# Expert weights of a two-layer decoder in one transfer an expert, sums behind their own down product, other tails

### What does this kernel compute?

```python
def hierarchical_moe(h, w_group, b_group, w_expert, b_expert, w1, w3, w2):
    ...
    def expert_block(args):
        xb, e = args
        return (jax.nn.silu(xb @ w1[e]) * (xb @ w3[e])) @ w2[e]
    y_disp = lax.map(expert_block, (x_disp.reshape(n_blocks, MOE_BLOCK, dm), blk_expert))
    ...
    out = jnp.zeros((n_tok, dm), h.dtype).at[tok_sorted].add(
        g_sorted[:, None].astype(h.dtype) * y_disp[dest])
```

### What does the change do?

Up and down weights of an expert lie side by side in one array and go to one slot of 24 KB a partition by one transfer; there are seven such slots, in as much memory as before. A slot is loaded again when its expert's down product is done. Experts 7 to 10 of a layer are loaded in two parts, each when the slot's part is free; experts 60 and 61 have their up weights ahead of the down halves. The up product of a pass waits for whole experts. Sums follow the down product of their own pass. The products that keep the clock up ahead of the last pass stay in layer 1 alone, and the branch for overflowing experts moves behind the last pass in layer 1.

```diff
-        UP_SLOT = [t % 7 if t < UP_LAST else (t - UP_LAST) % 6 for t in range(NE)]
+        SLOT = [t % 7 for t in range(NE - 8)] + [0, 1, 2, 4] + [3, 5, 0, 1]
+        PARTED = (7, 8, 9, 10)
+        ENDING = (NE - 4, NE - 3)
         HALVED = (NE - 2, NE - 1)
...
             for r, t in strip_slots(q):
-                if t not in HALVED:
-                    TE.wait_ge(s_w13[UP_SLOT[t]], 16 * up_turn(l, t))
-            if q == NP - 1:
+                if whole(t):
+                    TE.wait_ge(s_wt[SLOT[t]], 16 * turn(l, t))
+                elif t not in HALVED:
+                    TE.wait_ge(s_wu[t], 16 * (l + 1))
+            if q == NP - 1 and l:
                 keep_clock(4, 0)
...
                 te_up(n)
                 if q == 0:
                     places_tensor(l)
-                if 0 < q < NP - 1:
-                    if q - 1 not in DIRECT:
-                        te_combine(n - 1)
-                    te_rows(n + 1)
                 te_hidden(n)
                 te_down(n)
                 if q == 0:
+                    te_combine(n)
                     te_rows(n + 1)
-                if q in DIRECT:
+                elif q < NP - 1:
+                    te_rows(n + 1)
                     te_combine(n)
                 if q == NP - 1:
                     te_last(l)
-                if q == NP - 2:
+                if q == EXTRA_AT[l]:
                     extra_tensor(l, overflow(TE, l))
...
+        def part_load(t, l, e, lo, hi, s):
+            src = a["p_w"][l][bass.ds(e, 1), :, lo:hi].rearrange("a p n -> (a p) n")
+            nc.sync.dma_start(slots[SLOT[t]][:, lo:hi], src).then_inc(s, 16)
+
+        def whole_load(l, t, e):
+            part_load(t, l, e, 0, EW, s_wt[SLOT[t]])
...
+            def whole_loads(todo):
                 for t, e in todo:
...
+                    SP.wait_ge(s_dn, 2 * (NP * l + PASS_AT[before(t)]) + 2)
+                    whole_load(l, t, e)
+
+            early = experts(1) + experts(2) + experts(3)
+            SP.wait_ge(s_up, NP * l + 1)
+            for t, e in early[0:4]:
+                up_load(t, l, e, s_wu[t])
+            SP.wait_ge(s_dn, 2 * NP * l + 2)
+            for t, e in early[0:4]:
+                down_load(t, l, e, s_wd[t])
+            whole_loads(early[4:])
+            for q in range(4, NP - 1):
+                whole_loads(experts(q))
+            todo = experts(NP - 1)
+            for t, e in todo[0:2]:
+                SP.wait_ge(s_dn, 2 * (NP * l + PASS_AT[before(t)]) + 2)
+                up_load(t, l, e, s_wu[t])
+            SP.wait_ge(s_up, NP * l + NP - 1)
+            for kh in range(2):
+                for t, e in todo[2:4]:
+                    up_half_load(t, l, e, kh, s_uh[l][kh])
+            for nh in range(2):
+                for i, (t, e) in enumerate(todo):
+                    if i == 2 and nh == 0:
+                        SP.wait_ge(s_dn, 2 * (NP * l + NP - 1))
+                    down_half_load(t, l, e, nh, s_wl[l][nh])
...
+        EXTRA_AT = (NP - 2, NP - 1)
```

More of the change, by code:

```diff
@@ L45 @@
 RING = 4
+EW = KC * 2 * DE + FC * D
 def strips(block):
@@ L108, in hybrid_decoder @@
         x = sb("x", [P, TC, D])
-        rega = sb("region_a", [P, TC * D])
         regb = sb("region_b", [P, KC * T])
-        wbuf = sb("wbuf", [P, 2 * KC * 512])
-        spare = sb("spare", [P, 2 * D])
+        low = sb("low", [P, 3 * EW])
+        wbuf, rega, extra, spare = low[:, 0:8192], low[:, 8192:12288], low[:, 12288:16384], low[:, 16384:18432]
         gain = spare[:, 0:D]
         con = sb("con", [P, C_END])
-        extra = sb("extra", [P, 4096])
         smalls = sb("smalls", [P, 936])
@@ L1299, in hybrid_decoder @@
         rbias = sb("rbias", [P, 72])
-        R, R2 = spare[:, D:2 * D], scr[:, 0:1024]
+        R, R2 = wbuf[:, 6144:7168], scr[:, 0:1024]
         t8e = R2[:, 192:224].rearrange("p (c g) -> p c g", c=TC)
@@ L1349, in hybrid_decoder, with whole, before @@
         xyo = regb[0:XR, 3072:4096]
[L1351 to L1357, removed]
-        UP_SLOT = [t % 7 if t < UP_LAST else (t - UP_LAST) % 6 for t in range(NE)]
+        slots = [ring[b][:, :, :].rearrange("p a n -> p (a n)") for b in range(RING)]
+        slots += [low[:, 0:EW], low[:, 2 * EW:3 * EW], low[:, EW:2 * EW]]
+        w13 = [v[:, 0:4096] for v in slots]
+        w2 = [v[:, 4096:EW] for v in slots]
+        SLOT = [t % 7 for t in range(NE - 8)] + [0, 1, 2, 4] + [3, 5, 0, 1]
+        PARTED = (7, 8, 9, 10)
+        ENDING = (NE - 4, NE - 3)
         HALVED = (NE - 2, NE - 1)
-        UP_TURNS = [UP_SLOT[:NE - 2].count(b) for b in range(7)]
+        SPILL = (2, 4)
+        def whole(t):
+            return t not in PARTED + ENDING + HALVED
         def turn(l, t):
[L1364 to L1372, removed]
+            mine = [u for u in range(NE) if whole(u) and SLOT[u] == SLOT[t]]
+            return len(mine) * l + mine.index(t) + 1
+        def before(t):
+            return max(u for u in range(t) if SLOT[u] == SLOT[t])
         def strip_slots(q):
@@ L1399, in hybrid_decoder @@
         s_ostep = [sem(f"s_ostep{l}") for l in range(2)]
-        s_w13 = [sem(f"s_w13{b}") for b in range(len(w13))]
+        s_wt = [sem(f"s_wt{b}") for b in range(len(slots))]
+        s_wu = {t: sem(f"s_wu{t}") for t in PARTED + ENDING}
+        s_wd = {t: sem(f"s_wd{t}") for t in PARTED}
         s_uh = [[sem(f"s_uh{l}{kh}") for kh in range(2)] for l in range(2)]
         s_hb = [sem(f"s_hb{l}") for l in range(2)]
-        s_w2 = [sem(f"s_w2{b}") for b in range(SLOTS)]
-        s_gate, s_gate4 = sem("s_gate"), sem("s_gate4")
+        s_gate, s_gate2, s_gate4 = sem("s_gate"), sem("s_gate2"), sem("s_gate4")
         def keep_clock(n, bank=7):
@@ L1645, in hybrid_decoder @@
         SUMS = (3, 4, 6, 7)
-        DIRECT = (NP - 3, NP - 2)
         def gather(n):
@@ L1690, in te_up @@
                 for r, t in strip_slots(q):
-                    last = TE.matmul(ps[r, 2, :], xtr[:, k, r], up_weights(UP_SLOT[t], k),
+                    last = TE.matmul(ps[r, 2, :], xtr[:, k, r], up_weights(SLOT[t], k),
                                      start=k == 0, stop=k == KC - 1)
@@ L1707, in te_down @@
                 for r, t in strip_slots(q):
-                    TE.wait_ge(s_w2[t % SLOTS], 16 * turn(l, t))
+                    if t in PARTED:
+                        TE.wait_ge(s_wd[t], 16 * (l + 1))
             if n:
@@ L1719, in down_half @@
                 for r, t in strip_slots(q):
-                    last = TE.matmul(ps[r, 6 + nh, :], hidT[:, f, r], w2[t % SLOTS][:, at:at + 512],
+                    last = TE.matmul(ps[r, 6 + nh, :], hidT[:, f, r], w2[SLOT[t]][:, at:at + 512],
                                      start=f == 0, stop=f == FC - 1)
@@ L1807, in moe_scalar @@
                 gate(n)
-                if 0 < q < NP - 1:
+                yout(n)
+                if q < NP - 1:
                     rows(n + 1)
[L1810 to L1813, removed]
+                if q == EXTRA_AT[l]:
                     extra_scalar(l, overflow(S, l))
@@ L1862, in moe_vector @@
                 n = NP * l + q
-                if q == NP - 1:
+                if q:
                     pick(n)
@@ L1867, in moe_vector @@
                     index_vector(l)
[L1868 to L1871, removed]
                 hidden(n)
@@ L1876, in moe_vector @@
                 if q == 0:
+                    pick(n)
+                    all_added(n)
                     rows(n + 1)
-                if q < NP - 1:
-                    pick(n)
-                if q == 0:
                     extra_places(l)
+                elif q < NP - 1:
+                    rows(n + 1)
+                    all_added(n)
                 if q == 1:
                     extra_counts(l)
-                if q in DIRECT:
-                    all_added(n)
                 if q == NP - 1:
                     last_added()
-                if q == NP - 2:
+                if q == EXTRA_AT[l]:
                     extra_vector(l, overflow(V, l))
@@ L1892, in moe_vector, with up_load, down_load, up_half_load @@
                 raw_rates()
[L1894 to L1918, removed]
+        def part_load(t, l, e, lo, hi, s):
[3 more added lines that the diff above has]
+            part_load(t, l, e, 0, EW, s_wt[SLOT[t]])
+        def up_load(t, l, e, s):
+            part_load(t, l, e, 0, 4096, s)
+        def down_load(t, l, e, s):
+            part_load(t, l, e, 4096, EW, s)
+        def up_half_load(t, l, e, kh, s):
+            part_load(t, l, e, 2048 * kh, 2048 * (kh + 1), s)
+        def down_half_load(t, l, e, nh, s):
+            part_load(t, l, e, 4096 + D * nh, 4096 + D * (nh + 1), s)
         def moe_sync(l):
@@ L1923, in moe_sync, with experts @@
             SP.wait_ge(s_h, TC * (RANK[2 * l + 1] + 1))
-            down_load(l, 3)
+            whole_load(l, 5, 5)
             SP.wait_ge(s_fr, 2 * l + 2)
             SP.wait_ge(s_hst, 64 * l + 64)
-            up_load(l, 6)
+            whole_load(l, 6, 6)
```

(38 more changed lines are left out.)

### What did one profiled run look like?

The page is one execution under the profiler, slowest core; times in us unless marked ns, Lnnn a source line. Parts: engine busy times, 40 slices in busy tenths (PEclk is TensorE's granted clock), DMA queues, the critical chain, the costliest instruction groups (busy, mean ns, idle before and its releaser), DMA issues.

```text
span 1436.5 us, 16657 instructions
## 1 busy us (share of the span) xinstructions
PE 1218.6 (85%) x6416; PEld 557.6 (39%) x6416; DVE 606.9 (42%) x1195; ACT 255.8 (18%) x515; POOL 73.2 (5%) x75
## 2 busy tenths in 40 slices
PE   6989999796875886877999999997996867877887
PEld 5556445332322332322464566462332322322232
DVE  7999026353332232333216585153642232232243
ACT  5245112000000000000246653111000000000000
POOL 2013001000000000000000000000000000000000
PEclk9999999899998898999999999998998988988999
DMA  5100928999999999999501114458999999999996
GB/s 233 58 1 31 375 117 324 404 425 423 425 424 422 425 424 420 426 424 394 234 11 49 63 70 189 192 234 346 425 424 424 424 425 424 424 422 424 419 397 251
DMA packets 49314, 447.07 MB, mean 311 GB/s; under 512 B 8359, under 2 KB 8503, under 8 KB 15440
## 3 DMA queue, kind: packets, MB, share of 16 engines
q1 hardware_dynamic: 41184, 428.53, 71.7%
q0 software_dynamic: 6032, 11.09, 2.2%
q10 hardware_dynamic: 2016, 6.34, 1.1%
HBM read 449.49 MB, written 6.29 MB: 317 GB/s over the span
## 4 chain that ended last, share of the span: by engine, by line
PE 50%; DMA 39%; DVE 7%; issue 2%; ACT 1%; SPq 1%; DVEq 0%; POOLq 0%; ACTq 0%
DMA ring<-in_p_w 21%; PE ps L1691 18%; DMA region_a<-in_p_w 15%; PE ps L1046 4%; PE ps L938 3%; PE ps L1731 2%; PE ps L958 2%; PE ps L369 2%; PE ps L962 2%; PE ps L445 2%; PE ps L485 2%; PE ps L1720 2%; DMA region_b<-hrow,blkidx 2%; PE ps L1032 1%; PE ps L1003 1%
## 5 line engine op out<-in xcount | busy, mean ns | idle before, releaser
L1691 PE MATMUL ps<-ring,region_b 128*32 128x512 f32 (+1 forms) x1216 | 298.4, 665 | 77.8 <-DMA ring<-in_p_w 43.9
L1731 PE MATMUL ps<-region_b 128*128 128x512 f32 x544 | 242.6, 599 | 2.8 <-ACT region_b L1802 2.8
L1820 DVE TENSOR_TENSOR x<-ps,x 128x512 f32<-128x512 f32 x272 | 188.0, 691 | 55.1 <-PE ps L1731 51.7
L1691 PE MATMUL ps<-wbuf,region_b 128*32 128x512 f32 x288 | 159.2, 716 | 59.4 <-DMA ring<-in_p_w 58.1
L1831 DVE TENSOR_TENSOR scr<-scr,ps 128x256 f32<-128x256 f32 x36 | 15.2, 421 | 443.4 <-ACT scr L1795 443.4
L1691 PEld LDWEIGHTS ps<-ring,region_b 128*32 128x32 f32 (+1 forms) x1216 | 76.9, 127 | 224.4 <-issue 223.4
L1691 PE MATMUL ps<-extra,region_b 128*32 128x512 f32 x288 | 159.2, 716 | 0.0
L1731 PEld LDWEIGHTS ps<-region_b 128*128 128x128 f32 x544 | 100.8, 190 | 145.0 <-issue 138.6
L1691 PE MATMUL ps<-region_a,region_b 128*32 128x512 f32 x256 | 144.9, 731 | 0.0
L1720 PE MATMUL ps<-ring,scr 128*32 128x512 f32 x592 | 102.0, 596 | 12.9 <-DVE scr L1837 11.4
L1795 ACT ACTIVATE scr<-ps 128x256 f32<-128x256 f32 x36 | 13.8, 383 | 455.8 <-PE ps L1691 455.8
(11 more groups left out here) (326 smaller groups left out, 1553.6 us busy)
## 6 DMA issues: line engine op xcount, KB each, us to landing
ring<-in_p_w SPq DMA_DIRECT2D x72, 2048.0 KB, 24.7
ring<-in_p_w SPq DMA_DIRECT2D x74, 1024.0 KB, 24.0
wbuf<-in_p_w SPq DMA_DIRECT2D x18, 2048.0 KB, 21.1
extra<-in_p_w SPq DMA_DIRECT2D x18, 2048.0 KB, 25.3
wbuf<-in_p_w SPq DMA_DIRECT2D x36, 1024.0 KB, 26.6
region_a<-in_p_w SPq DMA_DIRECT2D x16, 2048.0 KB, 30.0
spare<-in_p_w SPq DMA_DIRECT2D x18, 1024.0 KB, 21.2
ring<-in_p_w SPq DMA_DIRECT2D x16, 512.0 KB, 15.0
```

Of the source, the lines that this page charges most:

```text
L1691: last = TE.matmul(ps[r, 2, :], xtr[:, k, r], up_weights(UP_SLOT[t], k), start=k == 0, stop=k == KC - 1)
L1731: TE.matmul(ps[:, SUMS[i % 4], :], back[:, i // 2, :], yo[:, (i % 2) * 512:(i % 2 + 1) * 512], start=True, stop=True).then_inc(s_cb, 1)
L1820: V.tensor_tensor(xs, ps[:, SUMS[i % 4], :], xs, ALU.add).then_inc(s_ca, 1)
```

### How fast was the old version?

| what | value |
|---|---|
| median of 3 runs | 1437.26 us (1436.7 to 1438.22) |
| the profiled execution | 1438.34 us, span 1436.5 us |
| PE busy | 1218.6 us (85%) |
| DVE busy | 606.9 us (42%) |
| weights and other loads by the SP queue | 428.53 MB in 41184 packets |
| DMA in the chain that ended last | 39% |

### What was predicted before the run?

Bound by streaming expert weights; layer 0 about even, layer 1 3 to 4 us late (about 8 less the stream's 5), plus a little for the branch: +4 to +5 us, so 1442 us, range 1430 to 1453.

### Did it help?

The edit cost 1.1% of the run time.

The changed kernel took 1451.8 us, median of 4 runs (1450.51 to 1453.44), against 1436.98 us for the kernel before: a ratio of 1.0107 (95% interval 1.0096 to 1.0119), 14.8 us slower. The profiled execution has a span of 1451.8 us, against 1436.5.

The account below looks back on a forecast made before the run.

Parts of the forecast that it names:

- What bounds the kernel: Middle of both MoE layers: streaming expert weights sets the time, DMA share 1.01 at 424 GB/s.
- Packet overhead: Expert weight stream: a 24 KB row takes about 911 ns against 926 for two, saving 1.6% or 7 us a layer.
- Idle DMA at the front: Front of each layer: loads behind pass 1 wait for its down product, an estimated 2 us of idle DMA.
- The up product waits for its pass's down weights: Layer ends: 4.2 MB of down weights must land before pass 16's up product, making it 10 us later in the same stream.
- the stream's 5 us: Each layer's weight stream was to end 5 us earlier, to be set against the later tail.
- hide 2 of the 10 us: End of layer 1: of the 10 us delay about 8 remain, since the last pass previously waited part of that time.
- Clock-keeping and branch: Layer ends: removed products return 5.37 us in layer 0; layer 1's branch ahead of the output stores costs a little.
- The rivals: Other cases for the rows' gain, about 1431 or 1453 us; overall chances: faster 0.27, within 0.2% 0.2, slower 0.53.
- without any gain by the rows: Weight stream: if 24 KB rows gain nothing, about 1453 us; no separate chance given.
- rows better by 2.5%: Weight stream: large rows 2.5% better than the mix, 11 us a layer, time near 1431 us; no separate chance given.

### Why the direction was right and the size was not

The forecast was 5 us slower, from 1437.26 to 1442 us. The measured kernel was 14.8 us slower, at 1451.8. The direction held, and so did the main mechanism: the up product of a pass now waits for that pass's down weights, and at the end of a layer this costs time. What was mis-sized is mainly what the larger rows would give back.

**What bounds the kernel: right for the middle of a layer.** The weights' stream does. When the sums were put back behind the next up product, the mean busy share of the DMA engines fell to 0.88 to 0.98 in most stretches of 40 us and the kernel took 1494.5 us.

**Packet overhead: right in kind, half the size, and used up elsewhere.** The forecast took 1.6%, or 7 us a layer, from 428 GB/s with 16 KB rows and 418 with 8 KB rows. With each expert sent in two transfers the changed kernel took 1458.9 us, 7.1 more, so whole transfers are worth 7.1 us over both layers together. Alone, ahead of layer 0, 24 KB rows moved 436 and 442 GB/s. The Trainium skill, "DMA: Bandwidth & Descriptors", section "Where 436 GB/s comes from", puts the ceiling at 435.2 GB/s; this trace agrees to within 2%, in stretches of 8 us. Ahead of layer 1, they moved 423 and 424. From pass 4 to pass 16 the rate was 424 and 423 GB/s in the two layers, where the kernel before had 424 and 422: the share fell from 1.01 to 1.00, and that took back what the rows gave. That slots come free too late there is argued from the shares; it wasn't tried by itself.

**Idle DMA at the front: about right.** The forecast took 2 us a layer. The trace shows 2.0 and 1.5 us of idle time, and parting the loads of experts 7 to 13 took 2.8 us off the whole, with intervals that overlap.

**The up product waits for its pass's down weights: the main cause, and undersized.** The forecast had 4.2 MB more ahead of the seventeenth up product, that of pass 16, 10 us in the same stream, less 5 us by which the stream ends sooner (7 of the rows, less 2 at the front); it put layer 0 at about even and layer 1 at 3 to 4 us. The start of that product came 7.3 and 10.8 us later, and the layers took 3.6 and 10.9 us longer. The step that failed was to take the stream's 5 us off in full. They gave back about 3 us in layer 0 and nothing in layer 1, where the stream ended later and not sooner: its last bytes came some 456 us after the layer's first up product, where it was some 452. The second step that failed is in layer 1 alone. The forecast let the last pass hide 2 of the 10 us, and took the up product of pass 16 at 7.11 us. Behind some 10 us without work it ran from the low clock and took 9.50, and from there to the last sums it was 47.3 us, where it was 47.1: nothing was hidden. TensorE did its last two passes without a wait for the DMA, but all of it late. That the DMA idled 6.5 of 12 us behind pass 16, with two up loads alone in flight, is not on that chain. When the loads of pass 16 were sent in parts, ups first and each as soon as its part of the slot was free, the kernel took 1435.7 us: the 16.1 us that this gave back are more than the whole loss of 14.8. The up product of pass 4 was as late in that run as in the changed kernel (98.2 and 100.5 us after the layer's first, against 98.0 and 100.2). So waiting for whole experts through the middle delays every pass alike and costs little; the loss is made where a layer ends.

**The moved sums: not the cause.** Behind their own down product in the kernel before they gave 1439.1 us, 0.15% more (0.05 to 0.24%). In the changed kernel they set when a slot is free, and without them 42.7 us are lost.

**Clock-keeping and branch: right in kind.** The forecast gave 5.37 us for the products removed in layer 0, but overlooked that the up product behind the branch slows from 7.05 to 8.63 us without them; put back, they lengthened the end of the layer by 3.7 us and the run by 6.2. Removed in layer 1, they gave 2.5 us of their 3.43. The Trainium skill, "TensorE: Matmul & The Clock Gate", section "Why this matters for your kernels", warns of idle gaps between bursts of products. The trace agrees: in a stretch of 4 us that began idle, at 1396 us, the granted clock was 0.50, the 1.2 GHz level, and the up product there took 9.50 us, where one that followed other products took 7.05. The branch of layer 1, ahead of the output, held it up by 1.1 us; the forecast had called it a little.

**The rivals.** The forecast said that without any gain by the rows it would be about 1453 us. (By its own terms, 7 us a layer, that is 1456; and rows better by 2.5%, 11 us a layer in place of 7, give 1434 and not 1431.) Without that gain it was 1458.9, so the rest of the sum was too small by some 6 us. That the range, 1430 to 1453, held the result of 1451.8 is in part luck: its upper end stood for rows that gain nothing, and they did gain 7.1 us.

### What carries over to other kernels?

A larger transfer makes its first part as late as its last, and ties the buffer until the last use; in a stream that sets the time, look at the ends first, where what is in flight runs out. Keep large transfers in the middle, and at the front and the end send what the next product needs first, each part as soon as its own part of the buffer is free: that was 1432.7 us where mostly whole transfers took 1451.8. Count how many microseconds of stream are in flight when a step begins, and compare them with the time to the release that refills it. And compare rates over the same passes before calling a shorter stretch a faster stream: here the passes were 3.0 to 4.5 us shorter at the same rate.

### What did the runs show of the hardware?

Rows of 24 KB alone moved 436 and 442 GB/s ahead of layer 0 and 423 and 424 ahead of layer 1, against 428 with 16 KB and 418 with 8 KB; in the stream, with a gather and a release in each pass, 417 to 431 in stretches of 40 us. With the same slots, 24 KB rows streamed at 424 and 423 GB/s over twelve passes, and the same experts in rows of 16 and 8 KB at 418 and 420.

A transfer can be unfinished long after most of the DMA has gone idle. Behind pass 16 of layer 1 two up loads of 2.1 MB were in flight. The second was issued at 1383.5 us and landed 24.2 us later, at 1407.7; in the 9.5 us of the up product before that, the DMA moved only 179 GB/s, or 1.7 of the 4.2 MB. So 2.5 MB had been moved before the up product's own weights were all there. That some engines run ahead of the slowest by several microseconds would explain it; no run here shows the engines one by one, but in the kernel before the share fell from 1.01 to 0.07 over 9 us at the end of layer 1's loads (1414 to 1424 us), with no load left to issue. An overflow branch that is not taken cost TensorE 2.9 to 5.3 us on the chain.
